# Decoder trunk of two layers on eight cores: the first norm and weight mixing in one block, the output projection inside the feed-forward's, keys of two heads in one projection

## The diff under test

`setup`, `first_norm` and `lora_weights` become one block, `opening`. Its x has a place of its own in SBUF and is loaded at once; sums of squares are taken with single-column matmuls, the inverse root by a power on POOL over 4 columns, and spread over the partitions by matmuls with the identity. `rwkv_out` goes. Its 32 projections stand at the head of `ffn(0)`, on six PSUM banks, with the same kind of norm, and the norm of one group stands between the projections of later groups; that of the last group stands in the first steps of the up-projections. `w_o_rwkv` and three quarters of `zs` are read while the recurrence still runs. In `attention` one projection makes the keys of two heads, one on each half of the partitions; 16 transfers within SBUF, issued by SP, copy each head's keys to the other half.

```diff
+
     d = k.d
-    d_cst, v_set = k.sem("d_cst"), k.sem("v_set")
...
+    hg = [k.bf(OFF_H + i * 8208, 8 * 513).rearrange("p (c t) -> p c t", c=8) for i in range(4)]
+    k.wreset(OFF_Z)
+    xg = [A(8 * 512, F32).rearrange("p (c t) -> p c t", c=8) for _ in range(4)]
+    sq = [A(8 * 512, BF16).rearrange("p (c t) -> p c t", c=8) for _ in range(2)]
+    e4 = A(16, F32)
...
     def sp(e, w):
-        e.dma_start(out=k.f32(OFF_Z, NCST), in_=d["cst"][:, :]).then_inc(d_cst, 16)
+        e.dma_start(out=wide, in_=d["cst"][:, :]).then_inc(d_cst, 16)
         e.dma_start(out=k.par[:, 0:NPAR], in_=d["par"][:, :]).then_inc(d_cst, 16)
+        for tg in range(4):
+            e.dma_start(out=xg[tg], in_=d["x"][tg, :, :, :]).then_inc(d_x[tg], 16)
+        for tg in range(1, 4):
+            w.wait_ge(v_h, 9 * tg + 8)
+            e.dma_start(out=d["hs"][tg, :, :, :], in_=hg[tg]).then_inc(d_hs, 16)
+        w.wait_ge(d_hs, 48)
+
+    def act(e, w):
+        for tg in range(4):
+            w.wait_ge(d_x[tg], 16)
+            w.wait_ge(p_ss, tg - 1)
+            for c in range(8):
+                e.activation(sq[tg % 2][:, c, :], xg[tg][:, c, :], AF.Square).then_inc(a_sq, 1)
+
+    def pe(e, w):
+        def spread(tg):
+            w.wait_ge(g_rt, tg + 1)
+            for tb in range(4):
+                ins = e.matmul(k.bank(4 + tg, tb * 128, (tb + 1) * 128), rs[:, 4 * tg + tb:4 * tg + tb + 1].to_broadcast([128, 128]), k.ident,
+                               start=True, stop=True)
+            ins.then_inc(p_sb, 1)
+
+        w.wait_ge(v_set, 1)
+        for tg in range(4):
+            w.wait_ge(a_sq, 8 * (tg + 1))
+            for tb in range(4):
+                for c in range(8):
+                    ins = e.matmul(k.bank(tg, tb, tb + 1), sq[tg % 2][:, c, tb * 128:(tb + 1) * 128], k.onesb[:, 0:1], start=c == 0, stop=c == 7)
+            ins.then_inc(p_ss, 1)
+            if tg > 0:
+                spread(tg - 1)
+        spread(3)
 
     def dve(e, w):
+        def mean(tg):
+            w.wait_ge(p_ss, tg + 1)
+            e.tensor_scalar(e4[:, 4 * tg:4 * tg + 4], k.bank(tg, 0, 4), 1.0 / D, 1e-6, ALU.mult, ALU.add).then_inc(v_rs, 1)
+
         w.wait_ge(d_cst, 32)
-        wide = k.f32(OFF_Z, NCST)
         e.tensor_copy(k.cstb[:, 0:768], wide[:, 0:768])
         e.tensor_copy(k.cstb[:, 768:832], wide[:, 1280:1344])
         e.tensor_copy(k.cst[:, 0:128], wide[:, 0:128])
@@ -147,133 +201,23 @@
         e.tensor_scalar(k.par[:, NPAR + 72:NPAR + 80], k.par[:, 144:152], 0.5, None, ALU.mult)
         e.tensor_scalar(k.par[:, NPAR + 80:NPAR + 88], k.par[:, 152:160], 8.0, None, ALU.mult).then_inc(v_set, 1)
...
         w.wait_ge(v_set, 1)
+        mean(0)
         for tg in range(4):
+            if tg < 3:
+                mean(tg + 1)
+            w.wait_ge(p_sb, tg + 1)
             for c in range(8):
+                e.scalar_tensor_tensor(hg[tg][:, c, 1:513], xg[tg][:, c, :], k.pcol(0, c), k.bank(4 + tg), ALU.mult, ALU.mult).then_inc(v_h, 1)
...
     def pool(e, w):
+        def root(tg):
+            w.wait_ge(v_rs, tg + 1)
+            e.tensor_tensor(rs[:, 4 * tg:4 * tg + 4], e4[:, 4 * tg:4 * tg + 4], k.mhalf.to_broadcast([128, 4]), ALU.pow).then_inc(g_rt, 1)
...
+        e.memset(hg[0][:, :, 0:1], 0.0).then_inc(g_h0, 1)
+        w.wait_ge(v_set, 1)
+        root(0)
+        root(1)
         w.wait_ge(d_lw, 16 * 7)
-        for lo, hi, i in ((0, 64, 1), (64, 128, 4), (128, 288, 5)):
+        for n, (lo, hi, i) in enumerate(((0, 64, 1), (64, 128, 4), (128, 288, 5))):
             mu_bc = k.par[:, 64 + i * 8: 72 + i * 8].unsqueeze(2).to_broadcast([128, 8, hi - lo])
             om_bc = k.par[:, NPAR + i * 8: NPAR + i * 8 + 8].unsqueeze(2).to_broadcast([128, 8, hi - lo])
             e.tensor_tensor(la[:, :, lo:hi], raw[:, :, lo:hi], om_bc, ALU.mult)
+            if n < 2:
+                root(2 + n)
             ins = e.tensor_tensor(lb[:, :, lo:hi], raw[:, :, lo:hi], mu_bc, ALU.mult)
         ins.then_inc(g_lw, 1)
         w.wait_ge(g_lw, 1)
-
-    k.run(pool=pool)
+        w.wait_ge(g_h0, 1)
+
+    k.run(pe=pe, act=act, dve=dve, pool=pool, sp=sp)
 
 
 def lay(view, off, *dims):
@@ -351,9 +302,6 @@
...
+        def out_weights():
+            w.wait_ge(p_k, 24)
+            w.wait_ge(p_r, 24)
+            w.wait_ge(p_v, 24)
+            e.dma_start(out=wo, in_=d["w_o_rwkv"][:, :, :]).then_inc(d_wo, 16)
+
...
+            if u == 27: out_weights()
...
+            if m == 31:
+                w.wait_ge(p_k, NU)
+                w.wait_ge(p_r, NU)
+                w.wait_ge(p_v, NU)
+                w.wait_ge(d_z[0], stored(30))
+                w.wait_ge(d_z[1], stored(29))
+                for tg in range(3):
+                    e.dma_start(out=zl[tg], in_=d["zs"][tg, :, :, :]).then_inc(d_zl[tg], 16)
...
-def rwkv_out(k):
-    k.wreset(OFF_W + 8192)
-    wo = k.walloc(8 * 1024, BF16).rearrange("p (k f) -> p k f", k=8)
-    pn = PostNorm(k, k.wtop, 1, 0)
...
-    def sp(e, w):
-        for tg in range(4):
-            e.dma_start(out=zT[:, tg], in_=k.d["zs"][tg, :, :, :]).then_inc(d_zl[tg], 16)
-            e.dma_start(out=k.xT[:, :, tg * 512:(tg + 1) * 512], in_=k.d["x"][tg, :, :, :]).then_inc(d_x[tg], 16)
...
+    FRONT = 4
+    LATER = [(1, 0), (1, 1), (2, 0), (2, 1), (3, 0), (3, 1)]
+    ORDER = [[(4, 0), (4, 1), (0, 0), (4, 2), (0, 1), (4, 3)] + LATER, [(0, 0), (0, 1)] + LATER][l]
+    norm = lambda stage, g: 12 * l + ORDER.index((stage, g))
+    added = lambda hf: 32 + 16 * (2 * l + hf)
 
...
+            elif stage == FRONT:
+                w.wait_ge(a_fs, 8 * (g + 1))
...
+        def project(G, oc):
+            j = 8 * G + oc
+            w.wait_ge(d_wo, 16)
+            w.wait_ge(d_zl[G], 16)
+            if j >= 6:
+                w.wait_ge(v_fo, j - 5)
+            for kk in range(8):
+                ins = e.matmul(k.bank(j % 6), wo[:, kk, oc * 128:(oc + 1) * 128], zT[G][:, kk, :], start=kk == 0, stop=kk == 7)
+            ins.then_inc(p_fo, 1)
+
+        if l == 0:
+            for f in range(4):
+                for oc in range(8):
+                    project(f, oc)
+                    if f > 0 and oc == 1: stat(FRONT, f - 1)
+                    if f > 0 and oc == 3: spread(FRONT, f - 1)
+                    if f > 1 and oc == 5: stat(0, f - 2)
+                    if f > 1 and oc == 7: spread(0, f - 2)
+        else:
+            stat(0, 0)
+            stat(0, 1)
+            spread(0, 0)
+            spread(0, 1)
...
+                if l == 0 and hf == 0 and n == 0: stat(FRONT, 3)
+                if l == 0 and hf == 0 and n == 2: spread(FRONT, 3)
...
+        def front_square(G, oc):
+            w.wait_ge(v_fo, 8 * G + oc + 1)
+            if G > 1:
+                w.wait_ge(p_ns, norm(FRONT, G - 2) + 1)
+            e.activation(sq[G % 2][:, oc, :], o[:, oc, gs[G % 2]], AF.Square).then_inc(a_fs, 1)
...
+        if l == 0:
+            for f in range(4):
+                for oc in range(8):
+                    front_square(f, oc)
+                    if f > 1 and oc == 3: squares(0, f - 2)
...
+        def front_out(G, oc):
+            w.wait_ge(p_fo, 8 * G + oc + 1)
+            if G > 1:
+                w.wait_ge(g_dx, 8 * (G - 2) + oc + 1)
+            e.tensor_copy(o[:, oc, gs[G % 2]], k.bank((8 * G + oc) % 6)).then_inc(v_fo, 1)
+
+        def front_scaled(G, c):
+            w.wait_ge(p_nb, norm(FRONT, G) + 1)
+            e.scalar_tensor_tensor(o[:, c, gs[G % 2]], o[:, c, gs[G % 2]], k.pcol(1, c), k.bank(7), ALU.mult, ALU.mult).then_inc(v_nm, 1)
+
+        if l == 0:
+            for f in range(4):
+                for oc in range(8):
+                    front_out(f, oc)
+                    if f > 0 and oc == 1: mean(FRONT, f - 1)
+                    if f > 0 and oc >= 4:
+                        front_scaled(f - 1, 2 * (oc - 4))
+                        front_scaled(f - 1, 2 * (oc - 4) + 1)
+                    if f > 1 and oc == 6: mean(0, f - 2)
+                    if f > 2 and oc < 2:
+                        for c in range(4 * oc, 4 * oc + 4): normed(0, 0, c)
+            for c in range(8): normed(0, 1, c)
...
+                if l == 0 and hf == 0 and n == 0: mean(FRONT, 3)
+                if l == 0 and hf == 0 and 3 <= n < 11: front_scaled(3, n - 3)
...
+        def front_residual(G, c):
+            w.wait_ge(d_x[G], 32)
+            w.wait_ge(v_nm, NM0 + 8 * norm(FRONT, G) + c + 1)
+            e.tensor_tensor(xs(c, G // 2, G % 2), xs(c, G // 2, G % 2), o[:, c, gs[G % 2]], ALU.add).then_inc(g_dx, 1)
...
+        if l == 0:
+            for f in range(3):
+                root(FRONT, f)
+                for c in range(8):
+                    front_residual(f, c)
+                    if f > 0 and c == 5: root(0, f - 1)
...
+                if l == 0 and hf == 0 and n == 0: root(FRONT, 3)
+                if l == 0 and hf == 0 and 4 <= n < 12: front_residual(3, n - 4)
...
+    def sp_front(e, w):
+        e.dma_start(out=zT[3], in_=d["zs"][3, :, :, :]).then_inc(d_zl[3], 16)
```

(177 more changed lines are left out.)

17 lines of the change are left out of this document (3 added, 14 removed).

## What the kernel has to compute

```python
D_MODEL, SEQ, HEAD_DIM, KV_HEADS, ATTN_HEADS, D_FF = 1024, 2048, 64, 4, 16, 2816

def rms_norm(x, g):
    return x * rsqrt(mean(x * x, axis=-1, keepdims=True) + 1e-6) * g

for l in range(2):
    h = rms_norm(x, norm_g[l, 0])
    if l == 0:
        h = rwkv7_time_mix(h, ...)        # recurrence over 64-wide heads; ends in: (y * g) @ w_o
    else:
        h = swa_sink_attention(h, k_sh, v_sh, ...)   # window 128, 16 query heads on 4 K/V heads
    x = x + rms_norm(h, norm_g[l, 1])
    h = conv_ffn(rms_norm(x, norm_g[l, 2]), ...)     # up, 3-tap causal conv, gelu(a) * u, down
    x = x + rms_norm(h, norm_g[l, 3])
    if l == 0:
        kv = rms_norm(x, kv_g) @ w_kv      # (2048, 1024) @ (1024, 512)
        k_sh, v_sh = split(kv)             # 4 heads of 64 each
```

## Where the time went without the edit

| | |
|---|---|
| time, median of 3 runs | 2687.25 us (2685.32 to 2688.21) |
| the profiled execution: its own time, span of its slowest core | 2690.13 us, 2688.2 us |
| spans of the eight cores | 2653.5 to 2688.2 us |
| PE busy | 2164.0 us (81%) |
| DVE, ACT, POOL busy | 1494.5, 1163.9, 1079.3 us |
| mean granted clock of PE on that core | 0.885 |

### One profiled run, no edit

The page is one execution under the profiler, slowest core; times in us unless marked ns, Lnnn a source line. Parts: engine busy times, 40 slices in busy tenths (PEclk is TensorE's granted clock), DMA queues, the critical chain, the costliest instruction groups (busy, mean ns, idle before and its releaser), DMA issues. The chain is left out here.

```text
span 2688.2 us, 67417 instructions; the slowest of 8 cores (2653.5 to 2688.2 us)
## 1 busy us (share of the span) xinstructions
PE 2164.0 (81%) x26752; PEld 1194.0 (44%) x26752; DVE 1494.5 (56%) x2187; ACT 1163.9 (43%) x1912; POOL 1079.3 (40%) x1053
## 2 busy tenths in 40 slices
PE   2278988888888846459999996688998669999995
PEld 0045655556555632134444443344554334444442
DVE  5356656666654514757727842366655447727842
ACT  3046555566565521134514420266656334514420
POOL 0236666667566531435415623200201234415623
PEclk7689988999998957779999997789897679999997
DMA  5222131221221116034443531611110034444733
GB/s 184 43 53 42 31 60 31 43 56 35 44 44 32 21 31 198 0 55 72 73 84 56 90 62 30 91 24 23 33 17 1 1 55 76 74 79 87 122 63 90
DMA packets 84532, 155.00 MB, mean 58 GB/s; under 512 B 33760, under 2 KB 35040, under 8 KB 82688
## 3 DMA queue, kind: packets, MB, share of 16 engines
q0 software_dynamic: 52480, 109.86, 25.0%
q1 hardware_dynamic: 31744, 40.84, 4.6%
HBM read 244.77 MB, written 15.73 MB: 97 GB/s over the span
## 5 line engine op out<-in xcount | busy, mean ns | idle before, releaser
L1172 PE MATMUL pp<-arena 128*128 128x512 bf16 x2816 | 612.5, 380 | 11.7 <-DVE arena L1320 11.3
L1172 PEld LDWEIGHTS pp<-arena 128*128 128x128 bf16 x2816 | 275.6, 98 | 345.0 <-issue 17.5
L1264 ACT ACTIVATE arena<-pp,par_sb 128x1024 f32<-128x1024 f32 x176 | 211.9, 1204 | 332.5 <-PE pp L1172 332.3
L1374 POOL TENSOR_TENSOR arena<-arena 128x1024 bf16<-128x1024 f32 x88 | 207.4, 2356 | 320.1 <-DVE arena L1292 201.0
L1185 PE MATMUL pp<-arena 128*128 128x512 bf16 x1408 | 309.2, 382 | 0.0
L1288 DVE SCALAR_TENSOR_TENSOR arena<-pp,par_sb,arena 128x1023 f32<-128x1023 f32 x176 | 225.5, 1281 | 106.0 <-ACT arena L1264 105.8
L752 ACT ACTIVATE arena<-pp 128x1536 bf16<-128x1536 f32 (+1 forms) x160 | 204.8, 1280 | 76.1 <-PE pp L576 62.9
L1290 DVE SCALAR_TENSOR_TENSOR arena<-pp,par_sb,arena 128x1022 f32<-128x1022 f32 x176 | 225.5, 1281 | 19.1 <-DVE arena L1288 0.9
L442 PE MATMUL pp<-arena 128*128 128x512 bf16 x768 | 203.2, 410 | 31.8 <-DVE arena L814 20.9
L1185 PEld LDWEIGHTS pp<-arena 128*128 128x128 bf16 x1408 | 138.6, 99 | 167.5 <-issue 4.9
L1326 DVE COPY arena<-pp 128x512 f32<-128x512 f32 x64 | 43.9, 690 | 225.7 <-PE pp L1185 225.7
(11 more groups left out here) (222 smaller groups left out, 4512.8 us busy)
## 6 DMA issues: line engine op xcount, KB each, us to landing
arena<-w_up POOLq DMA_DIRECT2D x176, 256.0 KB, 4.6
arena<-w_rkv POOLq DMA_DIRECT2D x32, 768.0 KB, 7.2
arena<-w_down POOLq DMA_DIRECT2D x32, 704.0 KB, 6.6
arena<-x SPq DMA_DIRECT2D x8, 2048.0 KB, 21.0
arena<-w_q POOLq DMA_DIRECT2D x32, 256.0 KB, 4.5
y<-arena SPq DMA_DIRECT2D x32, 256.0 KB, 2.4
arena<-zs SPq DMA_DIRECT2D x4, 1024.0 KB, 21.7
hs<-arena SPq DMA_DIRECT2D x3, 1026.0 KB, 4.7
```

The lines of the kernel that those rows point to most:

```text
L1172: ins = e.matmul(k.bank((n % 3) * 2 + g), wup[N % NW][:, kk, :], h[:, kk, gs[g]], start=kk == 0, stop=kk == 7)
L1264: e.activation(cv[n % 4], pair(n), AF.Identity, bias=cb(ch), scale=cw(2, ch)).then_inc(a_cv, 1)
L1374: e.tensor_tensor(G[:, i, :], cv[(2 * i) % 4], cv[(2 * i + 1) % 4], ALU.mult).then_inc(g_G, 1)
```

## A guess before measuring

Three stretches, each with its own limit: the beginning, where nothing overlaps, the output stage with PE waiting, and attention's key matmuls. 2687 - 37 - 89 - 8 = 2553 us, range 2533 to 2577.

## Measured

Change in run time: -4.3%.

The changed kernel takes 2571.9 us (2569.4 and 2574.3), against 2687.7 us for the kernel before. The ratio is 0.9567, 95% interval [0.9542, 0.9593]: 4.3% faster, 116 us. The profiled execution took 2569.4 us, the spans of its cores 2543.5 to 2567.7 us.

The account below looks back on a forecast made before the run.

Parts of the forecast that it names:

- The gain of the beginning: Kernel start to the recurrence's first matmul: starts near 55 us instead of 92.0, -37 us.
- that of attention: Attention: 64 of the 128 key matmuls go, worth 14 us, taken as -8 us because PE is not fully busy.
- the output stage: Recurrence's last work to first up-projection: 178 us become 83; with 6 us of costs elsewhere, -89 us net.
- PE's own work: Output stage: 57 us for 256 matmuls, 9 of statistics and 3 of slow clock at the start.
- the stalls: Output stage: 5 us of stalls, one of the terms in its forecast 83 us.
- The 3 us set down for reading zs: Recurrence's end: reading three groups of zs beside its last stores may cost 3 us.
- The 3 us for the fourth group's norm: Up-projection loop: the fourth group's norm moves into it and costs 3 us there.
- the 6.7 us: Beginning: time from DVE's end to the next block, taken over from the kernel before.

## Afterwards

### Why the prediction was right, and where it missed

The forecast was 2553 us, 134 us less than before, in a range of 2533 to 2577. Measured were 2571.9 us, 116 less. Direction, order of the stages and range held, the range by 5 us. The gain of the beginning was forecast at twice its size, that of attention at little more than half, and the two misses partly cancel: the beginning and the output stage gave 19 and 11 us less than forecast, the keys 9 more (6 in attention and 3 ahead of it, for shorter key loads that the forecast did not have).

- **The main cause of the gain is the output projection run under its own norms.** From the end of the recurrence to the first up-projection the kernel before took 180 us and the changed one 96, 84 of 112 us by which the mean span fell. The forecast took 95 us off this stretch and set 6 against it elsewhere, 89 net. With each group's norm put back before the next group's projections the stage took 148.7 us and the kernel 2624.9 us; with the output weights and zs read late the stage took 116.1 and the kernel 2591.1 us. So 53 us of the 84 are overlap, with the clock that it keeps up (0.87 granted, 0.73 without it), and 20 early reading. The remaining 11 I did not isolate; they fit the cheaper norm and the last group's norm, which now stands in the up-projections. (The serial order was stricter than that of the kernel before, which let four projections run ahead, so the shares are rough.)
- **The terms of that stage.** The stage was put at 83 us on the profiled core and was 92.3. PE's own work was forecast at 69 us and was 72. The term that was too small is the stalls: 5 us were set down, and PE waited 7.2 us for POOL's roots, 3.2 for ACT's squares and 0.7 for DVE, 11.1 in all. The roots came late because DVE took their means 3.8 and 5.4 us after the statistics had ended, behind copies and scalings ahead in its order, and POOL the roots 1.9 us after the means, behind its additions. The 3 us set down for reading zs beside the recurrence's last stores were not paid: the recurrence's last steps are 11.0, 9.1 and 7.5 us apart after the change and 11.0, 9.4 and 7.5 before it. The 3 us for the fourth group's norm among the up-projections came to about 1.4: the stretch from the first up-projection to the first key projection fell by 1.6, and the shorter key loads alone take 3.0 off it.
- **The beginning: the wrong step.** The forecast let the recurrence start at about 55 us, DVE starting near 25 and the next block coming 6.7 us after DVE's end, as before. It started at 72.4. DVE began at 29.9, since PE's order puts group 1's statistic, which waits for group 1's x, ahead of group 0's spread. It then stood idle 8.5 us for an inverse root behind POOL's wait for the low-rank weights, and ended at 62.1, 14 us later than forecast. Yet taking that idle time away gained 0.6 us: with the roots of groups 2 and 3 taken ahead of the wait for the weights DVE ended at 54.4 us and the recurrence still started at 71.8. The wait that ended the block was that for the stores of the normed input (`hs`), and the main step that failed is the 6.7 us that the forecast let pass between DVE's end and the next block. They were carried over from a schedule in which each core's stores were 9 us apart; here the last store alone took 10.0 us to land on the profiled core, and 14.9 to 16.9 each when DVE was faster. With the wait for the stores moved into the recurrence's block as well, the recurrence started at 56.5 us and the kernel took 2561.3 us. That 56.5 lies near the forecast's 55 is luck: DVE ended there at 56.7 us on core 2, not near 48, and the recurrence started 1 us after it, not 6.7.
- **Attention: the term was too small.** Of 14 us for the 64 key matmuls the forecast took 8, because the page shows PE at six to nine tenths there. The measured gain was 13.7 us. PE waits for other engines and transfers in only 42 of the 361 us of score steps. With the keys alone made as before (four projections per group, doubled weights, no transfers within SBUF) the stretch from the first key projection to the next up-projection was 14.9 us longer, and the waits in the score steps were 36 us.
- **Not explained.** The recurrence, whose code differs only by the early reads of output weights and zs, took 886.6 us in the mean before and 891.3 after; by core it ranges from 876 to 902 before and from 880 to 901 after, and the short ones show the higher clock (0.93 against 0.91 in the kernel before). The other runs had means of 888 to 897; the one without the early reads had 888.2, and one with them 888.7. No run separates the 4.7 us from this variation.

### What to carry to other kernels

When a serial block (projection, norm, addition) stands between two dense ones, merge it into its neighbour and interleave by token group: what counts is PE's waits in the gap, not its busy time. An earlier end of the computing inside a block gained nothing here while the block's end waited for stores; look at what the barrier waits for last, and move that wait to the first reader or overwriter. Before discounting a saving on PE because it is not fully busy, count its waits for other engines in that stretch: if they are few and short, the whole saving is real.
